# Cached-token attention moved from the tail into the prompt's attention stage, one head pair at a time

### What is the reference?

```python
h = rms_norm(x, norm_pre)
q, k, v, g_att, c_a, c_b, g_conv = split(h @ w_in)          # 2048 -> 4*1536 + 3*512
att = combine over (window, step) in ((128,1), (512,4), (2048,16)) of
      softmax(q k^T * 128**-0.5 + rel_bias) v               # keys of the prompt, or cache + new rows
c = conv(c_a * sigmoid(c_b));  c = silu(layer_norm(c)) @ conv_pw_w + conv_pw_b
mix = concat(att * silu(g_att), c * silu(g_conv))
y = x + rms_norm(mix @ w_out, norm_post)
new_kv_sample = concat(cache_kv, new k and v)[:, 4:]        # 4 x 2048 x (2*12*128) fp32 per core
```

### Which lines change?

The sample tokens' attention over the cache is done per pair of heads, inside the six rounds. Cache tiles of 128 rows by two heads (keys and values, 128 KB) are loaded as fp32 into slots (seven for pairs 0 to 3, five for pair 4, seven for pair 5), cast to bf16 on VectorE (keys) and ScalarE (values), and stored from the slot to the new cache. The background copy moves only the rows that no tile holds, in blocks with 12 rows of every 16. A unit is four or three tiles; each has transposes, scores and value products, and its sums are gathered in fp32. The prompt's keys are kept once, in natural order, and read with a step. In the tail, six output products over the 12 attention chunks are put under LayerNorm, and their last four chunks follow behind the pointwise product.

```diff
-    kTp = [tile(f"kTp{i}", 2048, BF16, at=kq_at[i] + 2048).rearrange("p (r i) -> p r i", r=4) for i in range(3)]
-    kTn = [tile(f"kTn{i}", 1152, BF16, at=kq_at[i] + 6144) for i in range(3)]
+    kT = [tile(f"kT{i}", 2048, BF16, at=kq_at[i] + 2048) for i in range(3)]
...
+    slot_at = [89600, 91648, 93696, o_mx + 16640, o_mx + 18688, o_mx + 20800, o_mx + 22848] + [o_hc + 16384 + 2048 * i for i in range(4)]
+    kv32 = [tile(f"kv32_{i}", 512, at=a).rearrange("p (x c) -> p x c", x=2) for i, a in enumerate(slot_at)]
+    k16 = tile("k16", 1024, BF16, at=95744).rearrange("p (k c) -> p k c", k=4)
+    v16 = tile("v16", 1024, BF16, at=97792).rearrange("p (k c) -> p k c", k=4)
+    kts = tile("kts", 1024, BF16, at=99840).rearrange("p (k h t) -> p k h t", k=4, h=2)
...
-    bg = [(b, r0, min(64, 2044 - r0)) for b in range(4) for r0 in range(0, 2044, 64)]
+    bg = [(b, g) for b in range(4) for g in range(0, 96, 4)]
...
+    slots_of = [[0, 1, 2, 3, 4, 5, 6]] * 4 + [[0, 1, 2, 5, 6], [0, 1, 2, 7, 8, 9, 10]]
+    ORDER = (3, 4, 5, 6, 0, 1, 2)
+    CTL = []
+    for p in range(6):
+        for n, (b, ct) in enumerate((b, ct) for b in range(4) for ct in ORDER):
+            CTL.append(Step("tile", p=p, b=b, ct=ct, i=slots_of[p][n % len(slots_of[p])]))
...
+    def load_tiles():
+
+        while asked[0] < len(CTL):
+            t = CTL[asked[0]]
+            if t.i in busy or t.i not in slot_free2:
+                return
+            busy[t.i] = t
+            t.load = d_kl[t.i].next() if t.ct > 2 else [d_kl[t.i].next() for _ in range(2)][-1]
+            add("dload", t=t, need=slot_free2[t.i])
+            asked[0] += 1
...
+        def stores(b, u):
+            def f():
+                for t in hold["tiles", b, u]:
+                    t.kept = [d_ks[t.i].next() for _ in range(1 if t.ct > 2 else 2 if t.ct else 4)][-1]
+                    add("dstore", t=t)
+            return f
+
+        def casts(b, u):
+            def f():
+                s = add("dcast", tiles=hold["tiles", b, u], kneed=k16_free, vneed=v16_free + x_end)
+                s.k, s.v = [], []
+                for t in s.tiles:
+                    s.k.append(v_k16.next())
+                    s.v.append(a_v16.next())
+                    slot_free2[t.i] = (s.k[-1], s.v[-1], t.kept)
+                    del busy[t.i]
+                hold["cast", b, u] = s
+            return f
+
+        def trans(b, u):
+            def f():
+                nonlocal k16_free
+                bb, _ = pj.next()
+                s = add("dtrans", n=len(hold["tiles", b, u]), b=bb, cast=hold["cast", b, u].k[-1], free=kts_free)
+                s.pe = pe_dt.next()
+                s.out = a_kts.next()
+                s.need = bank(bb, s.out)
+                k16_free = (s.pe,)
+                hold["kts", b, u] = s.out
+                load_tiles()
...
+        for b in range(4):
+            hold["tiles", b, 0] = [t for t in tl if t.b == b and t.ct > 2]
+            hold["tiles", b, 1] = [t for t in tl if t.b == b and t.ct < 3]
+        for b in range(4):
+            for u in range(2):
+                def first(b=b, u=u):
+                    stores(b, u)()
+                    casts(b, u)()
+                    trans(b, u)()
+                out += [first, score(b, u), value(b, u)]
...
-    copy_rate(14000)
+    copy_rate(30000)
+    x_done[0] = True
+    load_tiles()
     for p in range(6):
         A, after_A = attention(p)
         F = [G_(2 * p, 0), G_(2 * p, 1), G_(2 * p + 1, 0), G_(2 * p + 1, 1), GS(p)]
+        DD = cache_steps(p)
         n = p + 1
         if p < 5:
-            F += [Q(2 * n, 0), Q(2 * n, 1), KC(2 * n, 0), KC(2 * n, 1), KO(n, 0), KO(n, 1), KO(n, 2), KO(n, 3),
-                  Q(2 * n + 1, 0), Q(2 * n + 1, 1), QS(n), KC(2 * n + 1, 0), KC(2 * n + 1, 1)]
-            weave(F, A)
-            weave([KT(2 * n), KT(2 * n + 1), KVS(n, True), KS(n)] + V_steps(n), after_A)
+            F += [Q(2 * n, 0), Q(2 * n, 1), KC(2 * n, 0), KC(2 * n, 1), KO(n, 0), KO(n, 1), KVS(n), Q(2 * n + 1, 0), KT(n, 0), Q(2 * n + 1, 1),
+                  QS(n), KO(n, 2), KO(n, 3), KS(n), KC(2 * n + 1, 0), KT(n, 1), KC(2 * n + 1, 1, True)]
+            cut_at = len(DD) * 2 // 3
+            weave(F, A, DD[:cut_at])
+            weave(V_steps(n), after_A, DD[cut_at:])
...
+            weave(F, A, DD)
...
-    CS = [ctrans(0), cscore(*seq[0])]
-    for n, x in enumerate(seq):
-        nx = seq[n + 1] if n + 1 < len(seq) else None
-        if nx:
-            if nx[2] is not None:
-                CS.append(ctrans(nx[2]))
-            CS.append(cscore(*nx))
-        CS.append(cvalue(*x))
...
+    def out_part(tt, n4):
+        def f():
+            b = bankq.pop(0)
+            if n4 == 0:
+                o = O[tt] = Step("otile", tt=tt, b={})
+                o.i, o.need = yo_ring.next()
+                o.s4, o.yo = [], []
+            O[tt].b[n4] = b
+            s = add("opart", tt=tt, n4=n4, rows=128 if tt < 8 else 16, b=b, mixr=(v_mix.now(), v_fin.now()), wo=tuple(wo_done))
+            s.need = bank(b)
+        return f
...
     M += [ln(0), ln(1), ln(2)]
-    M += [pwise(oc, ci) for ci in range(3) for oc in range(4)]
+    M += [out_part(0, n4) for n4 in range(4)] + [out_part(1, n4) for n4 in range(2)]
     M.append(out_begin)
-    M += [out_bank(tt, n4) for tt in range(8) for n4 in range(4)]
-    for q in range(4):
-        CS.insert(3 + 7 * q, wo_quarter(1, q, cg_end))
-    weave(M, CS)
-    for n4 in range(4):
-        out_bank(8, n4)()
+    M += [pwise(oc, 0) for oc in range(4)]
+    M += [out_bank(0, n4) for n4 in range(4)] + [out_bank(1, n4) for n4 in range(2)] + [both(1, n4) for n4 in (2, 3)]
+    M += [pwise(oc, 1) for oc in range(4)]
+    M += [both(2, n4) for n4 in range(4)]
+    M += [pwise(oc, 2) for oc in range(4)]
+    M += [both(tt, n4) for tt in range(3, 9) for n4 in range(4)]
...
-            elif s.kind == "copy":
-                b, r0, nr = s.at
+            elif s.kind == "copy" and s.on == "sp":
                 e.wait_all(s.after)
-                h.dma_start(out=kvs_d[b, r0:r0 + nr, :], in_=ckv_d[b, 4 + r0:4 + r0 + nr, :],
-                            max_dma_last_dim=4096).then_inc(s.done[0], 16)
+                h.dma_start(out=blocks(kvs_d, s.at, 0), in_=blocks(ckv_d, s.at, 4)).then_inc(s.done[0], 16)
...
+            elif s.kind == "dload":
+                t = s.t
+                e.wait_all(s.need)
+                if t.ct > 2:
+                    r0 = 1536 + 128 * (t.ct - 3)
+                    src = ckv_d[t.b, r0:r0 + 128, :].rearrange("t (x c) -> t x c", x=2)[:, :, 256 * t.p:256 * t.p + 256]
+                    h.dma_start(out=kv32[t.i], in_=src).then_inc(t.load[0], 16)
+                else:
+                    for x in range(2):
+                        h.dma_start(out=kv32[t.i][:, x, :], in_=strided(ckv_d, t, x, 0, 0, 32)).then_inc(t.load[0], 16)
+            elif s.kind == "dstore":
+                t = s.t
+                e.wait_ge(t.load)
+                if t.ct > 2:
+                    r0 = 1536 + 128 * (t.ct - 3) - 4
+                    dst = kvs_d[t.b, r0:r0 + 128, :].rearrange("t (x c) -> t x c", x=2)[:, :, 256 * t.p:256 * t.p + 256]
+                    h.dma_start(out=dst, in_=kv32[t.i]).then_inc(t.kept[0], 16)
+                else:
+                    for x in range(2):
+                        for g0, g1 in (((0, 32),) if t.ct else ((1, 17), (17, 32))):
+                            h.dma_start(out=strided(kvs_d, t, x, -4, g0, g1), in_=kv32[t.i][4 * g0:4 * g1, x, :]).then_inc(t.kept[0], 16)
...
-                ins = h.matmul(dst.rearrange("p (r i) -> p r i", r=4), kTn[i][:, 128 * (x - 7):128 * (x - 7) + 128], qv[:, :, lo:lo + n // 4],
+                ins = h.matmul(dst.rearrange("p (r i) -> p r i", r=4), kT[i][:, 128 * x:128 * x + 128], qv[:, :, lo:lo + n // 4],
                                start=True, stop=True, skip_group_check=True)
             elif pat == 1:
                 lo = (0, 0, 128)[x - 1]
-                ins = h.matmul(dst, kTp[i][:, g, 128 * x:128 * x + 128], qv[:, g, lo:lo + n], start=True, stop=True, skip_group_check=True)
+                ins = h.matmul(dst, kT[i][:, 512 * x + g:512 * x + 512:4], qv[:, g, lo:lo + n], start=True, stop=True, skip_group_check=True)
             else:
                 r, j = x // 4, x % 4
-                ins = h.matmul(dst, kTp[i][:, r, j:512:4], qv[:, r, j:256:4], start=True, stop=True, skip_group_check=True)
+                ins = h.matmul(dst, kT[i][:, 4 * j + r:2048:16], qv[:, r, j:256:4], start=True, stop=True, skip_group_check=True)
...
+            elif s.kind == "dcast":
+                e.wait_all(s.vneed)
+                for k, t in enumerate(s.tiles):
+                    e.wait_ge(t.load)
+                    h.activation(v16[:, k, :], kv32[t.i][:, 1, :], AF.Copy).then_inc(s.v[k][0], 1)
...
+            elif s.kind == "dcast":
                 e.wait_all(s.kneed)
+                for k, t in enumerate(s.tiles):
+                    e.wait_ge(t.load)
```

(214 more changed lines are left out.)

381 lines of the change are left out of this document (185 added, 196 removed).

### What does the profiler show before the change?

The page is one execution under the profiler, slowest core; times in us unless marked ns, Lnnn a source line. Parts: engine busy times, 40 slices in busy tenths (PEclk is TensorE's granted clock), DMA queues, the critical chain, the costliest instruction groups (busy, mean ns, idle before and its releaser), DMA issues.

```text
span 1430.2 us, 21866 instructions; the slowest of 8 cores (1383.0 to 1430.2 us)
## 1 busy us (share of the span) xinstructions
PE 1064.6 (74%) x8688; PEld 685.1 (48%) x8688; DVE 458.2 (32%) x619; ACT 353.7 (25%) x639; POOL 74.7 (5%) x143
## 2 busy tenths in 40 slices
PE   1546258598997998899799889468865771589795
PEld 1424235276674755667476675234432430344342
DVE  2212323152433334333433432123331335323232
ACT  3222333132232132222213222111111225222221
POOL 1000000000000000000000000010011100111000
PEclk9868588799999999999899999679977885699998
DMA  9566856857897898699688998686579991799871
GB/s 239 122 157 144 235 194 140 187 154 140 230 164 172 182 176 188 141 206 173 150 204 146 207 200 171 142 142 159 150 136 166 160 173 22 179 164 193 207 196 33
DMA packets 83302, 237.53 MB, mean 166 GB/s; under 512 B 6434, under 2 KB 32322, under 8 KB 78035
## 3 DMA queue, kind: packets, MB, share of 16 engines
q1 hardware_dynamic: 37411, 152.35, 41.9%
q0 software_dynamic: 19408, 62.40, 30.0%
q10 hardware_dynamic: 26384, 21.39, 5.2%
HBM read 270.82 MB, written 128.36 MB: 279 GB/s over the span
## 4 chain that ended last, share of the span: by engine, by line
PE 52%; DMA 29%; DVE 7%; issue 5%; ACT 5%; SPq 1%; ACTq 0%; POOL 0%; DVEq 0%; POOLq 0%
PE bank L1164 18%; PE bank L1161 17%; PE bank L1354 7%; DMA kbs<-ckv 7%; DMA kvo<-st 5%; DMA ccr<-cconv 5%; DMA xt<-xo 4%; DMA xt<-xc 3%; PE bank L1288 2%; PE bank L1209 2%; DMA y<-yo 2%; DMA vscr<-Vn 1%; ACT junk L1415 1%; DVE ad L1621 1%; DMA V<-vscr 1%
## 5 line engine op out<-in xcount | busy, mean ns | idle before, releaser
L1164 PE MATMUL bank<-hTo,wbf 128*128 128x512 bf16 (+1 forms) x1728 | 289.6, 318 | 15.4 <-ACT st L1386 14.5
L1161 PE MATMUL bank<-wbf,hTo 128*128 128x256 bf16 (+1 forms) x1728 | 210.9, 286 | 48.7 <-DVE hTo L1578 29.8
L1161 PEld LDWEIGHTS bank<-wbf,hTo 128*128 128x128 bf16 (+1 forms) x1728 | 173.1, 101 | 79.6 <-issue 50.3
L1164 PEld LDWEIGHTS bank<-hTo,wbf 128*128 128x128 bf16 x1728 | 130.6, 99 | 148.1 <-issue 33.5
L1455 ACT ACTIVATE Pt<-bank 128x512 bf16<-128x512 f32 (+2 forms) x132 | 73.2, 559 | 225.7 <-DVE bank L1609 218.7
L1609 DVE SCALAR_TENSOR_TENSOR bank<-bank,Tt 128x512 f32<-128x512 f32 (+2 forms) x132 | 84.1, 646 | 131.6 <-PE bank L1188 72.9
L1161 PE MATMUL bank<-wbf,hTc 128*128 128x256 bf16 x768 | 92.1, 285 | 17.0 <-DVE hTc L1578 15.5
L1161 PEld LDWEIGHTS bank<-wbf,hTc 128*128 128x128 bf16 x768 | 78.0, 102 | 30.1 <-issue 17.8
L1164 PE MATMUL bank<-hTc,wbf 128*128 128x512 bf16 x384 | 88.3, 384 | 1.1 <-DVE hTc L1578 1.1
L1621 DVE RECIPROCAL ad<-ad 128x256 f32<-128x256 f32 x48 | 83.0, 1738 | 0.0
L1734 POOL DMA_DIRECT2D wbf<-win x60 | 32.0, 540 | 955.4 <-PE bank L1164 696.4
(11 more groups left out here) (145 smaller groups left out, 1087.5 us busy)
## 6 DMA issues: line engine op xcount, KB each, us to landing
kvs<-ckv SPq DMA_DIRECT2D x124, 768.0 KB, 12.7
wbf<-win POOLq DMA_DIRECT2D x60, 512.0 KB, 13.1
kvo<-st ACTq DMA_DIRECT2D x48, 256.0 KB, 8.7
kbs<-ckv POOLq DMA_DIRECT2D x28, 384.0 KB, 12.2
vbs<-ckv POOLq DMA_DIRECT2D x28, 384.0 KB, 14.6
xt<-xo SPq DMA_DIRECT2D x8, 1024.0 KB, 16.3
xt<-xc SPq DMA_DIRECT2D x8, 1024.0 KB, 13.6
xr<-xo SPq DMA_DIRECT2D x8, 1024.0 KB, 13.3
```

Source lines behind the costliest of these rows:

```text
L1161: ins = h.matmul(bk(s.b)[0:n, dst:dst + 256], src[:, k, t0:t0 + n], wbf[w.j][:, k, :], start=(k == 0), stop=(k == 15), skip_group_check=many)
L1164: ins = h.matmul(bk(s.b)[:, dst:dst + n], wbf[w.j][:, k, coff:coff + 128], src[:, k, t0:t0 + n], start=(k == 0), stop=(k == 15), skip_grou ...
```

### What were the times without the change?

| | |
|---|---|
| median of 3 runs | 1430.29 us (1427.97 to 1508.61) |
| profiled execution | 1432.08 us, span of the slowest core 1430.2 us |
| spans of the eight cores | 1383.0 to 1430.2 us |
| PE, PEld, DVE, ACT, POOL busy | 74%, 48%, 32%, 25%, 5% of the span |
| DMA | 237.53 MB in 83302 packets, mean 166 GB/s |
| HBM | 270.82 MB read, 128.36 MB written |
| chain that ended last | PE 52%, DMA 29%, DVE 7%, issue 5%, ACT 5% |

### What was predicted before the run?

TensorE was taken to set the pace in the attention stage. The terms summed as 1430 - 135 (tail) + 45 (attention stage) + 40 (fifth pair) = 1380 us, 8 times in 10 between 1310 and 1445 us.

### Faster or slower?

The kernel now needs 0.9% more time.

The changed kernel takes 1438.57 us (median of 10 runs, 1432.21 to 1570.6) against 1425.83 us before in the same comparison: ratio 1.009, 95% interval 1.0062 to 1.0119. It is a little slower, by 0.9%. The profiled execution has a span of 1437.8 us on its slowest core.

What follows compares the result with a forecast made beforehand.

Steps and rivals of the forecast that it cites:

- The tail gets 135 us shorter: Tail: 54 us of cached-attention products and 110 us of waits leave, less 30 us for LayerNorm's chain; 135 us shorter.
- LayerNorm's gap: Tail: LayerNorm's chain shows again once the waits go, except under six early output products; 30 us taken off the gain.
- The products come back in the attention stage: Attention stage: the 54 us of products return, about 10 us hide in TensorE's idle time, so it grows by 45 us.
- the three groups counted: Cached attention's transposes (28.4 us), scores (12.6 us) and value products (another 13 us): 54 us of products.
- Five slots make the fifth round 40 us longer: Fifth pair: eight units, each with a store and a load of about 11 us, take 176 us, not 125; 40 added.
- The path to slower: Fifth pair: crowded DMA keeps transfers at 16 us, casts block VectorE, ScalarE; 256 us, 1471 in all; slower by over 2%: 0.17.

### Why was the prediction wrong?

The forecast was 1380 us and faster by over 2%; measured were 1438.57 us, 0.9% slower than before. The main cause: in its new place the cached attention makes TensorE wait 159.4 us for VectorE's casts of the cache tiles. With two edits, the bias table loaded one round earlier (for the first round, the first tiles too) and the casts issued one unit earlier (in four of the six rounds), and nothing else changed, the kernel took 1346.30 us, 0.938 of the kernel before, where the change alone stands at 1.009.

- *The tail gets 135 us shorter.* It did: from the last value product of the prompt's attention to the end it was 419.9 us before and 280.3 us after, 139.6 us less on the slowest cores and 128 us less as the mean of the eight. The reasoning held too: products and waits leave (busy time falls by 60 us and idle time by 80 us, where the sum had 54, and 110 less 30), and LayerNorm's gap stays (TensorE busy 30.9 of 50 us behind 1250 us, with VectorE and the normalisation in its way).
- *The products come back in the attention stage, 54 us of them with 10 hidden in its idle time, and it grows by 45 us.* This is the step that failed. The stretch up to the last value product grew by 147 us: TensorE is busy 86 us longer there (770.4 to 856.2 us) and idle 61 us longer (240.2 to 301.6 us), where 10 us less idle time was booked. The products were booked somewhat low: the three groups counted left out the products of the sums and of the new rows, and all six take 63 us in the tail before; taken out of the rounds with both edits in place, they gave 68 us of time, in one execution, and 63 us of busy time. The larger part is what comes with them and was booked at nothing: each unit needs a cast on VectorE right ahead of its transposes, in lists that all engines take in order, and a bias table per pair from a queue that is blocked at that moment. The sum counted what the added work lasts and not what it stands behind. The waits for casts are 159.4 us; some 98 us of other idle time is gone from the same stretch, so that the net is 61 us. With both edits the rounds ended 44 us later than before as the mean of the eight cores, close to the 45 us booked, but by luck: 73 us more busy time and 29 us less idle time.
- *At the head of a round.* SyncE waits for the values' write to DRAM, and the small table is issued behind that wait: 44 KB that land in 6.8 us held VectorE back and, behind it, TensorE, which waited 9.7 to 13.4 us at the heads of five rounds and 37.5 us at the first, 94 us in all. In the first round ten tile loads stand ahead of the table, and a second table, the mask, behind it. With the table a round ahead, and in the first round the tiles too, the kernel took 1379.66 us, some 70 us less than with the change alone. The Trainium skill says on the page "PSUM — Partial Sum Buffer", section "Engine vs sequencer instructions", that "ScalarE/VectorE/GpSimdE queues are strict FIFO"; the trace agrees: VectorE casts tiles that are ready only when the table's addition has started, 0.17 us later.
- *Between the units.* 31 further waits of about 2.1 us, 65.5 us in all, came from casts that stand directly in front of the transposes that need them. With the casts behind the value products of the unit before, in four of six rounds, the kernel took 1407.39 us, some 44 us less.
- *Five slots make the fifth round 40 us longer.* They did not (the fifth pair of heads had five slots for its cache tiles, the others seven, and each unit was to wait for a store and a load). The waits for the values' write to DRAM, one toward the end of each of the first five rounds, begin at 370.1, 527.1, 680.3, 837.6 and 989.1 us: the second to fifth rounds are 157, 153, 157 and 151 us long, and the fifth, with five slots, is the shortest. A tile is 256 KB, 128 KB each of keys and values; the median store of one in a single piece lands in 6.9 us and the median load in 4.6 us, not in the 11 us that the sum took from stores in the chain of before, whose 15 to 17 us were the late ones of a median of 8.7. After the change, stores of tiles stand in the chain that ended last only in the sixth round, with seven slots, for 12.4 and 9.1 us, ahead of reloads and of the convolution's inputs on the same queue; TensorE waits 18.7 us for those inputs, where it waited 39.4 us before. This term is wrong by its whole size, in the direction that hid part of the other error.
- *The path to slower* was named as crowded DMA queues, with casts that hold up VectorE in order, and for the fifth pair alone. The outcome was slower, mostly by another way: VectorE did stand in order, but in every round and for the table's load, and the queues were not full. The DMA engines are busy 0.69 of the time from 400 to 550 and from 700 to 850 us, where they were 0.89 and 0.85, although the packets of the whole kernel went from 83302 to 157544; and with both edits the same packets went through in 1346.30 us. HBM reads fell from 270.82 to 226.75 MB, by 44 MB. That is the size of the 28 cache tiles (128 rows of keys and values of 12 heads in fp32), which are no longer read a second time for the copy.

What stays open: with both edits 48.5 to 66.0 us of waits for casts are left, by core, and whether the products would then run in that idle time was not tried. Of the busy time that the change added ahead of the tail (90 us as the mean of the eight cores), the products account for 63 us; 16 us went with the two edits, and the rest was not taken apart.

### What carries over to other kernels?

When work is moved into a stage that looks busy but has idle room, count for each step of it not only what it lasts but which list it stands in, directly behind what, and directly ahead of what: a 1 us cast with no lead cost 2 us each time, and a 44 KB table behind a blocked load cost TensorE some 10 us a round. A small load that an in-order engine needs at the start of a stage belongs a stage earlier, ahead of any transfer on the same queue that waits for another engine. A prediction of "waits leave the tail" has to be paired with a list of the waits that the new place will make.

### What did the runs show of the hardware?

Smaller packets did not cost what their number suggested. By the shares of the page, the main queue's packets took 256 ns for 4,072 bytes on average before (41.9% of 16 engines' 1430.2 us over 37411 packets, 152.35 MB) and 86 ns for 1,584 bytes after (43.8% of 1437.8 us over 116819 packets, 184.99 MB), that is 15.9 and 18.4 bytes a ns on each engine. With both edits (47.6% of 1341.7 us, the same packets) it was 87 ns. The two mixes differ: before, most of it was a copy from DRAM to DRAM. The Trainium skill gives 512 bytes as the least transfer for line rate on the page "DMA: Bandwidth & Descriptors", section "Specifications"; both averages lie above it, and the traces agree in so far as the smaller of the two lost no rate; no run here shows packets under 512 bytes by themselves. Many transfers also landed sooner, the weights in 9.3 us where it was 13.1, the new keys in 5.1 where it was 8.7; with both edits, where the DMA engines are busy 0.77 to 0.85 of the time in the rounds, these were 10.0 and 5.1 us.
